# Shifted value rows copied inside SBUF instead of through DRAM, in an eight-core hybrid attention kernel

## The chip, the cores and the metric

The kernel runs as one program on the 8 NeuronCores of one Trainium2 chip. The cores work on their own queries and exchange nothing, so the run takes as long as its slowest core. Each core has TensorE (PE), VectorE (DVE), ScalarE (ACT), GpSimd (POOL), SyncE (SP), which here only issues DMAs, and 16 DMA engines. The metric is device microseconds per execution, as the median of the runs.

## The reference

One layer of a streaming encoder over 2064 tokens (16 meta tokens, 2048 frames) of width 1024. After an RMSNorm one projection feeds three head groups, and their gated outputs go through one output projection:

- A: sparse attention. Per query an indexer scores all keys, and the 256 best are attended to.
- B: sliding-window attention.
- C: stick-breaking attention with 8 heads of 64, which is the stage this change touches:

```python
z = einsum('bqhd,bshd->bhqs', qb, k) * D_HEAD ** -0.5
sp = where(causal, softplus(z), 0.0)
tail = cumsum(sp, axis=3, reverse=True)
a = exp(where(causal, z - tail, -inf))
return einsum('bhqs,bshd->bqhd', a, v)
```

With r the running product of sigmoid(-z), a weight is a difference of two neighbouring r. The kernel moves that difference over to the values: it multiplies r with (value of the key before minus value of this key), so every value row is needed once in its own place and once shifted by one key.

## The kernel before

**Stages.** `project_tokens` (to about 190 us) projects the core's own queries and the latents. `keys_and_choice` (to 408 us) computes the keys of C for all tokens, the indexer's scores with the search for the 256 best (mostly DVE), and the values of C for all tokens. `stick_breaking` (410 to 517 us) is attention C, then come the mixers A and B and the output projection. Each engine has its own list of instructions, in program order, and waits on semaphores; a wait holds all that stands behind it on its engine.

**Keys and tiles.** The 2064 keys lie in `TILES` = 17 tiles: tile 0 is the 16 meta tokens, tiles 1 to 16 have 128 keys. The values of tile c are one product of 24 matmuls (4 parts), copied out by ACT (L1081) to `value_place`. Products run on PE at 5.6 us a tile; the last `LATE` = 2 (tiles 15 and 16) are done inside `stick_breaking`, between its first scores.

**The shifted values.** `store` (L1035) writes tile c of the values, 256 KB, from SBUF to the DRAM tensor `v_c`. `previous_values(k)` (L963 to 975) loads the same rows shifted by one key from there into one of `PREVIOUS` = 4 buffers, tile k-1's last row included. It waits on SP for the store of tile k and for the difference k-4, which frees the buffer. In `store(c)`, SP issues the store of c and then the load of c-1; the loads of tiles 15 and 16 both come at the end of the last `late_store`. `difference(k)` (POOL, L981) subtracts in place once its load has landed. `v_last` (L1511) fetches the last key's row of each group from `v_c`.

**POOL's order.** Differences 0 to 14 (`range(TILES - LATE)`), then, in `stick_breaking`, the wait for the last product, the memset of `pT_meta` (L1532), and differences 15 and 16. `pT_meta` is the buffer into which ACT copies transposed meta-token columns (L1638, `copy_bank`); its rows past 16 must be zero, so the first such copy waits for the memset.

**Who needs what on PE.** In `stick_breaking` PE writes scores (L1561), transposes r (L1574) into two PSUM banks that ACT empties in order, and multiplies with the differences (L1587, `values`), which waits for the difference of its highest tile. Steps are (query group, head): (1,0), (1,1), (0,0), (0,1), (1,2), (1,3), ...; r of a step is transposed two steps later.

**SP's order near the seam** (`load_early`, with `store(c)`): tile 8: first queries; 9: keys of head 0; 10, 12: the choices are stored; 12: keys of head 1 and a tail piece; 13: 6 query loads; 14: the keys of `SPLIT_HEADS` = (2, 3) up to column `TAIL_FROM` = 1720, then 4 query loads. Then come stores and loads of tiles 15 and 16, head 3's last keys, `v_last`, the gate, keys of heads 4 to 7, and the mixer's loads, which first wait for difference 16.

Of the kernel before, what the change touches and what calls it, by code (L numbers as in the profile page):

```python
# [27 lines left out]
P = 128  # L28
# [119 lines left out]
def project_tokens(nc, ps, key_weights, t, h_hi, h_lo, plain, ki, qi, wi, key_raw, eye, scr, c_stored):  # L148
# [125 lines left out]
    with ExitStack() as ctx:  # L274
# [29 lines left out]
        g_in, eye_in, scale_in, zeroed = sem("g_in"), sem("eye_in"), sem("scale_in"), sem("zeroed")  # L304
        warm_set = sem("warm_set")
        x_in = [sem(f"x_in{i}") for i in range(2 * BATCH)]
# [66 lines left out]
        def _(sp):  # L373
            def load_batch(b):
                for tok in range(BATCH * b, BATCH * b + BATCH):
                    s = tok % (2 * BATCH)
                    if tok >= 2 * BATCH:
                        sp.wait_ge(tr_done, tok - 2 * BATCH + 1)
                    if tok < META:
                        sp.dma_start(xt[:, s, :], t["x_own"][P * tok:P * tok + P, :]).then_inc(x_in[s], 16)  # L380
                    elif tok == META:
                        sp.wait_ge(zeroed, 1)
                        sp.dma_start(xt[0:N_META, s, :], t["meta_tokens"]).then_inc(x_in[s], 16)
                    else:
                        a = P * X_ORDER[tok - META - 1]
                        sp.dma_start(xt[:, s, :], t["x"][a:a + P, :]).then_inc(x_in[s], 16)
# [177 lines left out]
        def _(act):  # L564

            act.wait_ge(warm_set, 1)
            nc.scalar.activation(ljunk[:, 0:1], warm[:], ACT.Sqrt)
            act.wait_ge(zeroed, 1)

# [113 lines left out]
        def _(dve):  # L683
# [7 lines left out]

            nc.vector.memset(warm[:], 1.0).then_inc(warm_set, 1)
            nc.vector.memset(xt[:, META, :], 0.0).then_inc(zeroed, 1)
# [122 lines left out]
SMALL = 256  # L816
PREVIOUS = 4
PREVIOUS_FROM = 5


LATE = 2

SPLIT_HEADS = (2, 3)
TAIL_HEAD = 2
TAIL_FROM = halves(*score_units(1)[-1])[1][1]


def keys_and_choice(nc, ctx, ps, key_weights, last_latents, t, h_hi, h_lo, plain, ki, qi, wi, w_raw, scr, c_stored, places, first_keys, early_in):
# [100 lines left out]
    dve_step, sel_ready, sel_st = sem("dve_step"), sem("sel_ready"), sem("sel_st")  # L929
    v_st = [sem(f"v_st{i}") for i in range(2)]  # L930
    previous_in = [sem(f"previous_in{i}") for i in range(PREVIOUS)]
    v_zero, v_done, row_read = sem("v_zero"), sem("v_done"), sem("row_read")
    meta_zeroed = sem("meta_zeroed")

# [28 lines left out]
    def previous_values(sp, k):  # L963

        if k == 0:
            sp.wait_ge(v_zero, 1)
        if k >= PREVIOUS:
            sp.wait_ge(v_done, k - PREVIOUS + 1)
        if k < PREVIOUS:
            sp.wait_ge(v_st[k % 2], 16 * ((PREVIOUS + 2 - k % 2) // 2))  # L970
        else:
            sp.wait_ge(v_st[k % 2], 16 * (k // 2 + 1))
        c0, n = key_tile(k)
        a = 1 if k == 0 else 0
        sp.dma_start(previous_place(k)[a:n], scr["v_c"][c0 + a - 1:c0 + n - 1, :]).then_inc(previous_in[k % PREVIOUS], 16)

    def difference(pool, k):
        pool.wait_ge(previous_in[k % PREVIOUS], 16 * (k // PREVIOUS + 1))
        v = value_place(plain, w_raw, k)
        previous = previous_place(k)[0:key_tile(k)[1]].rearrange("p (k n) -> p k n", k=4)  # L980
        nc.gpsimd.tensor_tensor(v, previous, v, ALU.subtract).then_inc(v_done, 1)  # L981
# [5 lines left out]
    def load_early(sp, k):  # L987

        if k == 7:
            sp.wait_ge(w_lo_done, len(tiles))  # L990
            sp.dma_start(early_in["hidden"], t["stick_hidden"]).then_inc(early_in["hidden_in"], 16)
        elif k == 8:
            sp.wait_ge(pe_unit, len(units))
            for g in (1, 0):
# [14 lines left out]
        elif k == 13:  # L1009
            sp.wait_ge(sel_st, 16 * GROUPS)  # L1010
            for m in range(1, HEADS // 2):
                load_query_pair(sp, scr["q_c"][1], early_in["queries"][1][m], m, early_in["q_in"][1][m])
        elif k == 14:
            for h in SPLIT_HEADS:
                load_stick_keys(sp, scr, h, h_hi[:, h, :], early_in["kc_in"][h], 0, TAIL_FROM)
            for m in (1, 2):
                load_query_pair(sp, scr["q_c"][0], early_in["queries"][0][m], m, early_in["q_in"][0][m])

    def store(sp, u):
        kind, m, c = prods[u]  # L1020
        sp.wait_ge(hi_out, u + 1)
        if kind == "k":
# [5 lines left out]
            return  # L1028
        c0, n = key_tile(c)
        if c == PREVIOUS_FROM:  # L1030
            for k in range(PREVIOUS):
                previous_values(sp, k)
        elif c == PREVIOUS_FROM + 1:
            previous_values(sp, PREVIOUS)
        sp.dma_start(scr["v_c"][c0:c0 + n, :].rearrange("p (k n) -> p k n", k=4),  # L1035
                     value_place(plain, w_raw, c)).then_inc(v_st[c % 2], 16)
        if c > PREVIOUS_FROM:
            previous_values(sp, c - 1)
        load_early(sp, c)
# [28 lines left out]
    def high_part(act, u):  # L1068
# [8 lines left out]
        else:  # L1077
            n = key_tile(c)[1]
            if c == 0:
                act.wait_ge(meta_zeroed, 1)  # L1080
            ins = nc.scalar.activation(value_place(plain, w_raw, c), bank[0:n].rearrange("p (k n) -> p k n", k=4), ACT.Copy)  # L1081
# [23 lines left out]
    def _(pool):  # L1105
# [21 lines left out]
        pool.wait_ge(w_lo_done, n + 1)  # L1127
        nc.gpsimd.memset(w_raw[:, 0:4, :], 0.0).then_inc(meta_zeroed, 1)

        pool.wait_ge(prod_done, KEY_PRODUCTS + PREVIOUS_FROM)  # L1130
        nc.gpsimd.memset(previous_place(0)[0:1], 0.0).then_inc(v_zero, 1)
        for k in range(TILES - LATE):
            difference(pool, k)
# [180 lines left out]
    def late_store(sp, n):  # L1314
        store(sp, len(prods) - LATE + n)
        if n == LATE - 1:
            previous_values(sp, TILES - 1)

# [20 lines left out]
    def wait_values_stored(engine):  # L1339

        for i in range(2):
            engine.wait_ge(v_st[i], 16 * ((TILES + 1 - i) // 2))

# [80 lines left out]
def stick_breaking(nc, ctx, block, ps, seam, t, h_hi, h_lo, plain, ki, key_raw, eye, y_c, scr, places, first_keys, early_in):  # L1424
# [44 lines left out]
    y_hi_done, y_lo_done = sem("y_hi_done"), sem("y_lo_done")  # L1469
    wuk_zero, next_in = sem("wuk_zero"), sem("next_in")  # L1470
    pT_zeroed = sem("pT_zeroed")

# [30 lines left out]
    def _(sp):  # L1503
# [5 lines left out]
        for g in range(GROUPS):  # L1509
            last = group_keys(g) - 1  # L1510
            sp.dma_start(v_last[:, g, :], scr["v_c"][last, :].rearrange("(m p) -> p m", p=P),  # L1511
                         allow_slow_non_contiguous=True).then_inc(vlast_in, 16)
# [6 lines left out]
        for after, dst, src in loads:  # L1519
            if after is not None:  # L1520
                sp.wait_ge(pe_unit, head_scored(after))
            if dst is None:
                sp.wait_ge(wuk_zero, 1)
            else:
# [5 lines left out]
    def _(pool):  # L1530
        seam.wait_products_made(pool)
        nc.gpsimd.memset(pT_meta[:], 0.0).then_inc(pT_zeroed, 1)  # L1532
        for n in range(LATE):
            seam.late_difference(pool, n)
# [8 lines left out]
        pool.wait_ge(pe_unit, head_scored(WUK_AFTER))  # L1543
        nc.gpsimd.memset(later["wuk"], 0.0).then_inc(wuk_zero, 1)
        for i in range(1, len(gates)):
# [3 lines left out]
    def _(pe):  # L1549
        def fill(u):  # L1550
# [4 lines left out]
            else:  # L1555
                seam.wait_scores_taken(pe)
            pe.wait_ge(kc_in[h], 64 if h in SPLIT_HEADS else 32)
            pe.wait_ge(q_in[g][h // 2], early_in["q_count"][g][h // 2])
# [823 lines left out]
def scratch(nc):  # L2382
# [10 lines left out]
    scr["k_c"] = dram("k_c", (2, HEADS, DH, NKEY))  # L2393
    scr["v_c"] = dram("v_c", (NKEY, HEADS * DH))
    scr["gate"] = dram("gate", (GROUPS, P, 12, P))
# [143 lines left out]
```

## Time and profile before

| | |
|---|---|
| runs | 695.69, 696.84 and 720.43 us; median 696.84 |
| profiled execution | 698.26 us |
| its slowest core, core 1 | span 696.4 us (the next 693.5, the fastest 686.7) |
| PE busy | 623.3 us, 90% |
| DVE, ACT, POOL busy | 61%, 49%, 16% |
| HBM read, written | 66.18 MB, 22.50 MB |

The span runs from a core's first to its last instruction; 1.9 us of the profiled time lie around it. Positions below are us from the span's start on core 1. Granted clock 1.00 is TensorE at 2.4 GHz, 0.50 at 1.2 GHz. A DMA share of 1 means that all 16 DMA engines were busy.

### The profile page before, as it was taken

How to read it: one execution, taken by the hardware profiler on the slowest of the kernel's cores; microseconds unless marked ns; L12 is line 12 of the kernel's file. 1: busy time of each engine (PE TensorE's matmuls, PEld its weight loads, DVE VectorE, ACT ScalarE, POOL GpSimd, SP SyncE). 2: the span in 40 equal slices, each digit the busy share in tenths (PEclk: the TensorE clock that was granted, in tenths of full speed). 3: DMA queues.
4: the chain of work that ended last, by engine and by line, in shares of the span. 5: the costliest groups of instructions: out<-in, count | busy, mean ns of one | idle time of the engine just before them, and what ended most of it. 6: DMA issues, size and time to landing. Idle time of an engine off the chain costs nothing. (4 is left out here: it accounts for less than half of the span.)

```text
span 696.4 us, 11570 instructions; the slowest of 8 cores (686.7 to 696.4 us)
## 1 busy us (share of the span) xinstructions
PE 623.3 (90%) x4427; PEld 556.5 (80%) x4427; DVE 423.2 (61%) x710; ACT 343.3 (49%) x658; POOL 110.1 (16%) x95
## 2 busy tenths in 40 slices
PE   2967999997789999999999996889978989999795
PEld 1867999997788899997788885777766878898674
DVE  4662575547744745799999965286755454434345
ACT  4442655646655644144453123556655746566233
POOL 0231131210002110112004521220042321000000
PEclk9989899999999999999999998899998999999999
DMA  8989866633324261223225679999501200000071
GB/s 223 264 220 218 240 191 218 190 98 114 115 95 142 64 164 62 90 76 104 76 76 177 173 189 241 196 273 237 145 4 30 91 23 11 1 2 1 1 303 61
DMA packets 82516, 90.49 MB, mean 130 GB/s; under 512 B 9007, under 2 KB 69999, under 8 KB 81310
## 3 DMA queue, kind: packets, MB, share of 16 engines
q1 hardware_dynamic: 80046, 82.85, 43.0%
q0 software_dynamic: 2416, 6.91, 3.2%
q8 instruction: 36, 0.59, 0.4%
q14 instruction: 18, 0.15, 0.1%
HBM read 66.18 MB, written 22.50 MB: 127 GB/s over the span
## 5 line engine op out<-in xcount | busy, mean ns | idle before, releaser
L134 PE MATMUL first_ps<-h_hi,key_weights 128*128 128x416 f32 (+1 forms) x320 | 87.4, 355 | 2.4 <-PEq L274 1.9
L1061 PE MATMUL first_ps<-key_weights,h_hi 128*128 128x512 f32 (+1 forms) x272 | 85.3, 395 | 0.2 <-DVE m_stage L1288 0.2
L508 PE MATMUL first_ps<-h_hi 128*128 128x256 f32 (+1 forms) x240 | 72.4, 302 | 8.0 <-DVE p_stage L730 5.6
L508 PE MATMUL first_ps<-h_lo,h_hi 128*128 128x256 f32 (+1 forms) x240 | 70.5, 294 | 0.0
L508 PE MATMUL first_ps<-h_hi,h_lo 128*128 128x256 f32 (+1 forms) x240 | 70.0, 292 | 0.0
L1671 DVE TENSOR_TENSOR_SCAN m_rem<-m_rem,key_raw 128x1024 f32<-128x1024 f32 x16 | 36.6, 2287 | 42.3 <-ACT m_rem L1624 42.3
L134 PEld LDWEIGHTS first_ps<-h_hi,key_weights 128*128 128x128 f32 x320 | 59.7, 191 | 3.2 <-issue 2.9
L1061 PEld LDWEIGHTS first_ps<-key_weights,h_hi 128*128 128x128 f32 (+1 forms) x272 | 49.4, 183 | 13.8 <-issue 0.7
L1241 DVE TENSOR_SCALAR_CACHE_REDUCE plain_ki<-plain_first_keys,m_small 128x2064 f16<-128x2064 f32 x24 | 56.5, 2355 | 0.0
L134 PE MATMUL first_ps<-h_lo,key_weights 128*128 128x416 f32 (+1 forms) x160 | 56.5, 353 | 0.0
L508 PEld LDWEIGHTS first_ps<-h_hi 128*128 128x128 f32 x240 | 47.8, 199 | 9.0 <-issue 6.2
L1175 ACT ACTIVATE plain_qi<-m_row,m_small 128x1040 uint8<-128x1040 f32 x24 | 27.9, 1163 | 54.3 <-DVE m_small L1232 46.0
L1061 PE MATMUL first_ps<-key_weights,h_lo 128*128 128x512 f32 (+1 forms) x136 | 53.4, 392 | 0.0
L508 PEld LDWEIGHTS first_ps<-h_hi,h_lo 128*128 128x128 f32 x240 | 47.9, 199 | 0.0
L508 PEld LDWEIGHTS first_ps<-h_lo,h_hi 128*128 128x128 f32 x240 | 47.5, 198 | 0.0
L1574 PE MATMUL first_ps<-eye,m_rem 128*128 128x128 f32 (+1 forms) x208 | 31.9, 285 | 15.7 <-ACT m_pT_meta L1638 8.7
L1981 PE MATMUL mixed_ps<-h_lo,a_qa 128*128 128x344 f32 (+1 forms) x240 | 43.6, 320 | 0.1
L2119 ACT ACTIVATE a_pT<-mixed_ps 128x512 f32<-128x512 f32 (+1 forms) x56 | 31.1, 595 | 24.9 <-PE mixed_ps L2016 17.0
L1574 PEld LDWEIGHTS first_ps<-eye,m_rem 128*128 128x128 f32 (+1 forms) x208 | 23.7, 141 | 19.9 <-ACT m_pT_meta L1638 9.5
L1170 ACT ACTIVATE first_ps<-first_ps 128x688 f32<-128x688 f32 (+1 forms) x40 | 26.9, 672 | 24.5 <-PE first_ps L1150 23.8
L527 PE MATMUL first_ps<-p_lat_hi,h_hi 128*128 128x192 f32 (+1 forms) x136 | 37.5, 276 | 1.6 <-ACT p_latr L633 1.6
L1981 PEld LDWEIGHTS mixed_ps<-h_lo,a_qa 128*128 128x128 f32 x240 | 34.8, 188 | 4.0 <-issue 1.9
(267 smaller groups left out, 1417.6 us busy)
## 6 DMA issues: line engine op xcount, KB each, us to landing
p_xt<-in_x SPq DMA_DIRECT2D x16, 512.0 KB, 6.8
plain_h_hi<-in_w_own SPq DMA_DIRECT2D x15, 512.0 KB, 6.8
plain_h_lo<-in_w_own SPq DMA_DIRECT2D x15, 512.0 KB, 7.3
s_k_c<-m_stage SPq DMA_DIRECT2D x32, 208.0 KB, 2.3
h_hi<-s_k_c SPq DMA_DIRECT2D x8, 516.0 KB, 13.9
key_raw<-in_w_key SPq DMA_DIRECT2D x8, 512.0 KB, 3.8
s_v_c<-plain_h_lo SPq DMA_DIRECT2D x16, 256.0 KB, 4.1
plain_h_lo<-s_v_c SPq DMA_DIRECT2D x16, 256.0 KB, 4.1
```

The source lines that it names most:

```text
L134: ins = nc.tensor.matmul(bank[:, 0:c1 - c0], w, h, start=k == 0 and j == 0, stop=k == KT - 1 and j == 2, skip_group_check=True)
L508: ins = nc.tensor.matmul(out, w, h, start=k == 0 and j == 0, stop=k == KT - 1 and j == 2)
L527: ins = nc.tensor.matmul(latent_bank(j), h, w, start=d == 0 and i == 0, stop=d == KT - 1 and i == 2)
L1061: ins = nc.tensor.matmul(out, h, w, start=k == 0 and j == 0, stop=k == KT - 1 and j == 2, skip_group_check=True)
L1170: nc.scalar.activation(slot(n), slot(n), ACT.Relu).then_inc(act_unit, 1)
L1175: nc.scalar.activation(junk, row(0), ACT.Sign, scale=-1.0, bias=mids[:, 0, k:k + 1], accum_out=up[:, 0, k:k + 1]).then_inc(counted, 1)
L1241: chain(nc.vector.tensor_scalar(order, row(1), mids[:, 1, k:k + 1], None, ALU.is_ge, ALU.add, accum_out=up[:, 1, k:k + 1]))
L1574: ins = nc.tensor.transpose(bank[0:n, P * i:P * i + P], rem[w % REMS][:, c0:c0 + n], eye[:])
L1671: nc.vector.tensor_tensor_scan(upper[:, ::-1], upper[:, ::-1], hidden[:, ::-1], 1.0, ALU.mult, ALU.max).then_inc(upper_done, 1)
L1981: ins = nc.tensor.matmul(scores_of(u)[:, half, :], qa[:, x, h, q], ca[:, c, a:b], start=j == 0, stop=j == 2)
L2119: nc.scalar.activation(turned(b)[0:n, 0:w], ps[0:n, 4 + b % T_BANKS, 0:w], ACT.Copy).then_inc(act_T, 1)
```

## The change

- The values no longer go to DRAM. SP copies rows 0 to 111 and rows 112 to 126 of a tile inside SBUF, one partition further, in two DMAs. Only the last row of a tile (2 KB) goes to a small DRAM tensor `v_row` and comes back into row 0 of the next tile's buffer.
- In `store(c)` SP issues the row store of c, the two copies of c itself (no longer of c-1), and the row load of c-1, which waits until row c-1 has been stored. A difference waits for the copies, the row, and the store of its own last row.
- POOL does differences 0 to 13 in the first block and 14 to 16 behind the memset of `pT_meta`.
- Keys of heads 2 and 3 come in three pieces: columns 0 to 1039 with tile 8 (`FIRST_PIECE` = 1040), 1040 to 1719 with tile 14, and the tail as before.
- Some semaphores are merged (`zeroed`, `v_zero`, `pT_zeroed`), which adds a wait of DVE and two of POOL on their own memsets.

```diff
-        if k == 0:
-            sp.wait_ge(v_zero, 1)
         if k >= PREVIOUS:
             sp.wait_ge(v_done, k - PREVIOUS + 1)
-        if k < PREVIOUS:
-            sp.wait_ge(v_st[k % 2], 16 * ((PREVIOUS + 2 - k % 2) // 2))
-        else:
-            sp.wait_ge(v_st[k % 2], 16 * (k // 2 + 1))
-        c0, n = key_tile(k)
-        a = 1 if k == 0 else 0
-        sp.dma_start(previous_place(k)[a:n], scr["v_c"][c0 + a - 1:c0 + n - 1, :]).then_inc(previous_in[k % PREVIOUS], 16)
+        rows, place = value_place(plain, w_raw, k), previous_place(k)
+        n = key_tile(k)[1]
+        for a, b in [(0, n - 1)] if k == 0 else [(0, SHIFTED), (SHIFTED, n - 1)]:
+            sp.dma_start(place[a + 1:b + 1].rearrange("p (k n) -> p k n", k=4), rows[a:b]).then_inc(previous_in[k % PREVIOUS], 16)
+
+    def store_last_row(sp, k):
+        n = key_tile(k)[1]
+        sp.dma_start(scr["v_row"][k:k + 1].rearrange("a (k n) -> a k n", k=4),
+                     value_place(plain, w_raw, k)[n - 1:n]).then_inc(row_st[k % 2], 16)
+
+    def wait_row_stored(engine, k):
+        last = max(k, PREVIOUS_FROM - (PREVIOUS_FROM - k) % 2)
+        engine.wait_ge(row_st[k % 2], 16 * (last // 2 + 1))
+
+    def load_last_row(sp, k):
+        wait_row_stored(sp, k)
+        sp.dma_start(previous_place(k + 1)[0:1], scr["v_row"][k:k + 1]).then_inc(row_in[k % PREVIOUS], 16)
 
     def difference(pool, k):
-        pool.wait_ge(previous_in[k % PREVIOUS], 16 * (k // PREVIOUS + 1))
+        pool.wait_ge(previous_in[k % PREVIOUS], 32 * (k // PREVIOUS + 1) - (16 if k % PREVIOUS == 0 else 0))
+        if k == 0:
+            pool.wait_ge(v_zero, 2)
+        else:
+            pool.wait_ge(row_in[(k - 1) % PREVIOUS], 16 * ((k - 1) // PREVIOUS + 1))
+        wait_row_stored(pool, k)
...
         elif k == 8:
+            wait_keys_stored(sp)
+            for h in SPLIT_HEADS:
+                load_stick_keys(sp, scr, h, h_hi[:, h, :], early_in["kc_in"][h], 0, FIRST_PIECE)
             sp.wait_ge(pe_unit, len(units))
...
         elif k == 14:
             for h in SPLIT_HEADS:
-                load_stick_keys(sp, scr, h, h_hi[:, h, :], early_in["kc_in"][h], 0, TAIL_FROM)
+                load_stick_keys(sp, scr, h, h_hi[:, h, :], early_in["kc_in"][h], FIRST_PIECE, TAIL_FROM)
...
-        c0, n = key_tile(c)
-        if c == PREVIOUS_FROM:
-            for k in range(PREVIOUS):
-                previous_values(sp, k)
-        elif c == PREVIOUS_FROM + 1:
-            previous_values(sp, PREVIOUS)
-        sp.dma_start(scr["v_c"][c0:c0 + n, :].rearrange("p (k n) -> p k n", k=4),
-                     value_place(plain, w_raw, c)).then_inc(v_st[c % 2], 16)
-        if c > PREVIOUS_FROM:
-            previous_values(sp, c - 1)
+        store_last_row(sp, c)
+        for k in {PREVIOUS_FROM: range(PREVIOUS), PREVIOUS_FROM + 1: range(PREVIOUS, c + 1)}.get(c, (c, )) if c >= PREVIOUS_FROM else ():
+            previous_values(sp, k)
+            if k >= 1:
+                load_last_row(sp, k - 1)
         load_early(sp, c)
...
-        nc.gpsimd.memset(w_raw[:, 0:4, :], 0.0).then_inc(meta_zeroed, 1)
+        nc.gpsimd.memset(w_raw[:, 0:4, :], 0.0).then_inc(v_zero, 1)
+        pool.wait_ge(v_zero, 1)
...
-        for k in range(TILES - LATE):
+        for k in range(TILES - LATE - 1):
             difference(pool, k)
...
-        if n == LATE - 1:
-            previous_values(sp, TILES - 1)
...
-            last = group_keys(g) - 1
-            sp.dma_start(v_last[:, g, :], scr["v_c"][last, :].rearrange("(m p) -> p m", p=P),
+            sp.dma_start(v_last[:, g, :], scr["v_row"][group_keys(g) // P].rearrange("(m p) -> p m", p=P),
                          allow_slow_non_contiguous=True).then_inc(vlast_in, 16)
...
-        for n in range(LATE):
+        for n in range(-1, LATE):
             seam.late_difference(pool, n)
...
-            pe.wait_ge(kc_in[h], 64 if h in SPLIT_HEADS else 32)
+            pe.wait_ge(kc_in[h], 96 if h in SPLIT_HEADS else 32)
```

## Rows read from the trace of the kernel before

**Rows 1.** Head of the page: span of the slowest core
```profile
span 696.4 us, 11570 instructions; the slowest of 8 cores (686.7 to 696.4 us)
```

**Rows 2.** Core 1 in 4 us windows: busy by engine, TensorE clock, DMA share, GB/s
```profile
432.00:436.00 4.00, 0.00 (x0) 0.00 (x0) 0.00 (x0) 0.00 (x0) 0.16 (x1) 0.50 0.84 234
...
440.00:444.00 4.00, 4.00 (x43) 3.49 (x42) 0.00 (x0) 1.58 (x3) 1.27 (x1) 0.78 0.99 221
```

**Rows 3.** TensorE's waits, 400 to 450 us: core 1, then core 2
```profile
PE first_ps L1574 <- ACT m_pT_meta L1638: 8.7, 1, 8.7
...
PE first_ps L1574 <- ACT m_pT_meta L1638: 7.0, 1, 7.0
```

**Rows 4.** TensorE's timeline, core 1: start, length, instruction, [idle before it, releaser]
```profile
428.43 0.66 PE L1574 MATMUL first_ps<-eye,m_rem 128*128 128x128 f32 x4 [0.21 <-ACT m_pT L1638]
437.77 1.11 PE L1574 MATMUL first_ps<-eye,m_rem 128*128 128x128 f32 x4 [8.68 <-ACT m_pT_meta L1638]
438.53 1.22 PE L1561 MATMUL first_ps<-ki,h_hi 128*128 128x260 f32 x4
...
441.38 2.11 PE L1587 MATMUL first_ps<-m_pT,plain_h_lo 128*64 128x128 f32 x32
...
445.23 0.90 PE L1561 MATMUL first_ps<-h_hi,qi 128*128 128x344 f32 x4
...
461.21 0.72 PE L1561 MATMUL first_ps<-h_hi 128*128 128x260 f32 x4
...
467.00 0.90 PE L1561 MATMUL first_ps<-h_hi,qi 128*128 128x344 f32 x4
```

**Rows 5.** ScalarE's timeline, core 1
```profile
425.33 0.60 ACT L1081 ACTIVATE plain_h_lo<-first_ps 128x512 f32<-128x512 f32 x1 [3.42 <-PE first_ps L1061]
...
428.22 0.66 ACT L1624 ACTIVATE m_rem<-first_ps 128x520 f32<-128x520 f32 x1
437.45 0.27 ACT L1638 ACTIVATE m_pT_meta<-first_ps 16x128 f32<-16x128 f32 x1 [8.57 <-POOL m_pT_meta L1532]
```

**Rows 6.** GpSimd's timeline, core 1
```profile
424.25 1.29 POOL L981 TENSOR_TENSOR plain_h_lo<-plain_h_lo 128x512 f32<-128x512 f32 x1 [3.85 <-DMA plain_h_lo<-s_v_c]
435.84 1.26 POOL L981 TENSOR_TENSOR plain_h_lo<-plain_h_lo 128x512 f32<-128x512 f32 x1 [10.30 <-DMA plain_h_lo<-s_v_c]
437.04 0.31 POOL L1532 MEMSET m_pT_meta<- 128x256 f32 x1
...
441.72 1.27 POOL L981 TENSOR_TENSOR plain_h_lo<-plain_h_lo 128x512 f32<-128x512 f32 x1 [2.04 <-DMA plain_h_lo<-s_v_c]
```

**Rows 7.** DMA issues on SyncE's queue, core 1 (length: issuing, not landing)
```profile
408.06 0.32 SPq L985 DMA_DIRECT2D s_sel<-plain_qi  x1
...
418.44 2.39 SPq L1404 DMA_DIRECT2D h_hi<-s_k_c  x4
420.87 2.53 SPq L102 DMA_DIRECT2D h_hi<-s_q_c  x4
423.44 2.37 SPq L1035 DMA_DIRECT2D s_v_c<-plain_h_lo  x1
425.91 1.03 SPq L975 DMA_DIRECT2D plain_h_lo<-s_v_c  x1
...
434.31 2.51 SPq L975 DMA_DIRECT2D plain_h_lo<-s_v_c  x2
...
441.05 4.94 SPq L1404 DMA_DIRECT2D h_hi<-s_k_c  x8
```

**Rows 8.** Part 6 of the page and the DMA view: count, KB each, us to landing
```profile
s_v_c<-plain_h_lo SPq DMA_DIRECT2D x16, 256.0 KB, 4.1
...
ki<-p_cst SPq DMA_DIRECT2D x16, 64.0 KB, 2.0
...
c_v_last<-s_v_c SPq DMA_DIRECT2D x2, 2.0 KB, 3.9
```

**Rows 9.** All 36 DMAs that write or read the DRAM tensor v_c: us to landing
```profile
DMA to landing us min/median/max: 1.6/4.0/10.8
```

More of the change, by code:

```diff
@@ L304, in project_tokens @@
         g_in, eye_in, scale_in, zeroed = sem("g_in"), sem("eye_in"), sem("scale_in"), sem("zeroed")
-        warm_set = sem("warm_set")
         x_in = [sem(f"x_in{i}") for i in range(2 * BATCH)]
@@ L381, in load_batch @@
                     elif tok == META:
-                        sp.wait_ge(zeroed, 1)
+                        sp.wait_ge(zeroed, 2)
                         sp.dma_start(xt[0:N_META, s, :], t["meta_tokens"]).then_inc(x_in[s], 16)
@@ L564, in _ @@
         def _(act):
-            act.wait_ge(warm_set, 1)
+            act.wait_ge(zeroed, 1)
             nc.scalar.activation(ljunk[:, 0:1], warm[:], ACT.Sqrt)
-            act.wait_ge(zeroed, 1)
+            act.wait_ge(zeroed, 2)
             def squares(b):
@@ L690, in chain @@
                 dve.wait_ge(dve_step, done[0])
-            nc.vector.memset(warm[:], 1.0).then_inc(warm_set, 1)
+            nc.vector.memset(warm[:], 1.0).then_inc(zeroed, 1)
+            dve.wait_ge(zeroed, 1)
             nc.vector.memset(xt[:, META, :], 0.0).then_inc(zeroed, 1)
@@ L817 @@
 PREVIOUS = 4
+SHIFTED = 112
 PREVIOUS_FROM = 5
@@ L824 @@
 TAIL_HEAD = 2
+FIRST_PIECE = key_tile(9)[0]
 TAIL_FROM = halves(*score_units(1)[-1])[1][1]
@@ L929, in keys_and_choice @@
     dve_step, sel_ready, sel_st = sem("dve_step"), sem("sel_ready"), sem("sel_st")
-    v_st = [sem(f"v_st{i}") for i in range(2)]
+    row_in = [sem(f"row_in{i}") for i in range(PREVIOUS)]
+    row_st = [sem(f"row_st{i}") for i in range(2)]
     previous_in = [sem(f"previous_in{i}") for i in range(PREVIOUS)]
     v_zero, v_done, row_read = sem("v_zero"), sem("v_done"), sem("row_read")
-    meta_zeroed = sem("meta_zeroed")
     block = ctx.enter_context(nc.Block())
@@ L963, in previous_values, with difference @@
     def previous_values(sp, k):
-        if k == 0:
-            sp.wait_ge(v_zero, 1)
         if k >= PREVIOUS:
             sp.wait_ge(v_done, k - PREVIOUS + 1)
-        if k < PREVIOUS:
-            sp.wait_ge(v_st[k % 2], 16 * ((PREVIOUS + 2 - k % 2) // 2))
-        else:
-            sp.wait_ge(v_st[k % 2], 16 * (k // 2 + 1))
-        c0, n = key_tile(k)
-        a = 1 if k == 0 else 0
-        sp.dma_start(previous_place(k)[a:n], scr["v_c"][c0 + a - 1:c0 + n - 1, :]).then_inc(previous_in[k % PREVIOUS], 16)
-    def difference(pool, k):
-        pool.wait_ge(previous_in[k % PREVIOUS], 16 * (k // PREVIOUS + 1))
+        rows, place = value_place(plain, w_raw, k), previous_place(k)
[12 more added lines that the diff above has]
+        sp.dma_start(previous_place(k + 1)[0:1], scr["v_row"][k:k + 1]).then_inc(row_in[k % PREVIOUS], 16)
+    def difference(pool, k):
+        pool.wait_ge(previous_in[k % PREVIOUS], 32 * (k // PREVIOUS + 1) - (16 if k % PREVIOUS == 0 else 0))
+        if k == 0:
+            pool.wait_ge(v_zero, 2)
+        else:
+            pool.wait_ge(row_in[(k - 1) % PREVIOUS], 16 * ((k - 1) // PREVIOUS + 1))
+        wait_row_stored(pool, k)
         v = value_place(plain, w_raw, k)
@@ L1079, in high_part @@
             if c == 0:
-                act.wait_ge(meta_zeroed, 1)
+                act.wait_ge(v_zero, 1)
             ins = nc.scalar.activation(value_place(plain, w_raw, c), bank[0:n].rearrange("p (k n) -> p k n", k=4), ACT.Copy)
@@ L1341, in wait_values_stored @@
         for i in range(2):
-            engine.wait_ge(v_st[i], 16 * ((TILES + 1 - i) // 2))
+            engine.wait_ge(row_st[i], 16 * ((TILES + 1 - i) // 2))
     return block, Seam(late_product, late_high_part, late_store, late_difference, wait_scores_taken, wait_choice_made, wait_keys_stored,
@@ L1469, in stick_breaking @@
     y_hi_done, y_lo_done = sem("y_hi_done"), sem("y_lo_done")
-    wuk_zero, next_in = sem("wuk_zero"), sem("next_in")
-    pT_zeroed = sem("pT_zeroed")
+    pT_zeroed, next_in = sem("pT_zeroed"), sem("next_in")
     def head_scored(h):
@@ L1522, in _ @@
             if dst is None:
-                sp.wait_ge(wuk_zero, 1)
+                sp.wait_ge(pT_zeroed, 2)
             else:
@@ L1543, in _ @@
         pool.wait_ge(pe_unit, head_scored(WUK_AFTER))
-        nc.gpsimd.memset(later["wuk"], 0.0).then_inc(wuk_zero, 1)
+        pool.wait_ge(pT_zeroed, 1)
+        nc.gpsimd.memset(later["wuk"], 0.0).then_inc(pT_zeroed, 1)
         for i in range(1, len(gates)):
@@ L2393, in scratch @@
     scr["k_c"] = dram("k_c", (2, HEADS, DH, NKEY))
-    scr["v_c"] = dram("v_c", (NKEY, HEADS * DH))
+    scr["v_row"] = dram("v_row", (TILES, HEADS * DH))
     scr["gate"] = dram("gate", (GROUPS, P, 12, P))
```

## The prediction

> **What bounds the kernel now.** I first read the head of the page: the slowest core, core 1, spans 696.4 us [rows 1]. The profiled execution took 698.26 us, 1.9 more, and stands 1.42 over the median of 696.84. TensorE is busy for 90% of the span, so the change can only gain where TensorE stands idle, or runs at the lower clock, near the values of C. The four-microsecond windows around the change show one such place: from 432 to 436 us no engine but GpSimd (0.16 us) does anything, the granted clock is 0.50 (1.2 GHz), and the DMA engines are 84% busy [rows 2]. Everything waits for a transfer.
>
> The waits name the chain. TensorE waits 8.7 us on core 1 for a ScalarE copy into `pT_meta`; core 2 has the shortest such wait, 7.0, and all eight lie between the two or within 0.1 of them [rows 3]. That copy stands at 437.45 after 8.57 us of waiting for GpSimd's memset [rows 5]. The memset itself takes 0.31 us and needs nothing but the last product, whose copy ScalarE began at 425.33. It stands at 437.04 because difference 14 stands ahead of it on GpSimd, and that waited 10.30 us, to 435.84, for its shifted rows [rows 5, 6]. These were asked for at 425.91, behind four key loads, four query loads and a store that alone kept the queue 2.37 us [rows 7].
>
> So the wait for a memset is really a wait for a full DMA queue. From 408.06 to 425.91 SP put about 5.8 MB on it (sizes from the shapes: the choice 0.26, head 1's keys 1.06 and tail 0.17, ten query loads 1.28, three stores and two loads of value tiles 1.28, heads 2 and 3 four times 64 x 1720 x 4 bytes, 1.76). The load of tile 15, which waits for the last of these stores, could be issued at 434.31 [rows 7], 26.2 us after the first: 0.22 MB per us.
>
> **The memset freed from difference 14.** GpSimd then reaches it after difference 13, which ended before 425.6 even now [rows 6], and after the last product, near 425.3 [rows 5]. It ends by 426. The next holder is ScalarE itself, busy until 428.22 + 0.66 = 428.88 [rows 5]; its meta copy then ends near 429.15. TensorE's last transposes before the gap end at 428.43 + 0.66 = 429.1 [rows 4]. The next ones start near 429.3 instead of 437.77: **8.4 us**. What is left of the gap is about 0.2.
>
> **The clock.** After the gap TensorE runs at half clock for about 4 us; the window at 440 shows a mean of 0.78 [rows 2]. Upper bound: 4 us at half clock hold 2 us of work, so 2.0 gained. For the value I compare one piece of the program at both levels: from the second score fill of a (0, odd head) step to the first fill of the next step it takes 445.23 - 438.53 = 6.7 us behind the gap, and 467.00 - 461.21 = 5.8 two heads later: 0.9. The transposes before that fill add 0.76 - 0.4 = 0.4 (start to start 437.77 to 438.53, against half of it at full clock) [rows 4]. **1.3 us**, between 0.9 and 2.0.
>
> **Values off DRAM.** Per tile this removes a 256 KB store and a 256 KB load and adds 224 + 30 KB of copies, a 2 KB store and a 2 KB load. The trace has one kind of copy inside SBUF, the 64 KB pieces into `ki`: 2.0 us to landing; a 256 KB value store has 4.1 at the median, most of it under load [rows 8]. So an on-chip tile costs between 2.0 and 4.1 alone; I take the store's, being nearest in bytes and run length. It is hidden for tiles up to 14, since the copy is issued with its own tile, one product (5.6 us) sooner than the load was, and nobody but the differences waits.
>
> **SP's queue.** Tiles 13 and 14 each issue four DMAs where there were two. At 0.60 us an issue (2.39 for four) [rows 7] that is 2.4 us, less about 1 for the waits on stores that go. The key loads at tile 14 start near 419.5 instead of 418.44 and the queries end near 424.5. Then: row store 15 at 424.8, copies 15 to 426, row load 14 to 426.6, row store 16, copies 16 to 428.4, row load 15 at 428.5, which must find row 15 stored. Behind a late row stand head 3's tail, the gate, the keys of heads 4 to 7 and the mixer's loads, all in SP's order. As planned they move from 434.31 to about 429 and the keys from 441.05 to about 434 [rows 7], 5 to 7 us sooner, while their use moves by 9 to 10. TensorE never waited for these keys (its long waits in this stretch are those of [rows 3]) and head 4 is first used at 467.00 [rows 4], 26 us after its issue, so this costs nothing.
>
> **Keys of heads 2 and 3 in three pieces.** 1.06 MB leave the crowded stretch for tile 8, six products (33 us) sooner, where TensorE runs on products and no key is due. The cost there is four issues, 2.4 us, ahead of queries that are first used in `stick_breaking`, two tiles of products before the last: hidden; without that cover it would be 2.4 us. In the crowded stretch the queue carries up to row store 15: 5.8 - 1.28 (value stores and loads) + 0.5 (copies 13 and 14) - 1.06 = 4.0 MB, at 0.22 MB per us 18 us, so it is empty near 426, hardly after the row is issued. That is why I expect row 15 stored by 428.
>
> **What is late next: difference 16.** `values` needs it for the last quarter of its first 32 matmuls: 441.38 + 3/4 x 2.11 = 443.0 now [rows 4], which is just when difference 16 ends now, 441.72 + 1.27 [rows 6]. Moved by 8.4 + 0.9 or so, TensorE wants it at 433.7. It needs row 15: issued at 428.5, with 3.9 us for a 2 KB DMA [rows 8] it lands at 432.4, and the difference ends at 433.7, no earlier than wanted. A 2 KB load can land in 1.6 (the shortest on this tensor) or in 10.8 (the longest) [rows 9]: 431.4 to 440.6. I take 3.9, and 0.3 us of new wait.
> Here the Trainium skill speaks against the change: SBUF — State Buffer, "The DMA setup-cost knee", gives every transfer a fixed cost of about 2 us however small. Two in series are 4 us where one load of the whole tile paid it once. An estimate from that page: 424.8 + 2, then 428.5 + 2 + 1.3 = 431.8, no wait at all. The shortest landing here is 1.6, roughly the page's figure; under load the rows say more.
>
> The merged semaphores order an engine behind its own short memsets: nothing.
>
> **The sum.** 8.4 + 1.3 - 0.3 = 9.4 us. Behind the stage the loads are released by TensorE's own progress, so all of it reaches the end. Core 1 was the slowest by 2.9 us and its wait is among the longest; the shortest wait, core 2's, is 1.7 us shorter [rows 3], so none overtakes it. 698.26 - 9.4 = 688.9 for such an execution, less 1.42: **687.4 us** as a median. With gains of 8 to 10.7 (8.7 + 2.0) it is 686.1 to 688.8, and with the scatter of the runs (695.7 to 698.3) 684.5 to 690.
>
> **Rivals.**
> *The wait moves to difference 16* (0.17). The queue stays as full as now, because small DMAs use it badly or the copies are slow. Row 15, issued at 424.8, then takes the 8.4 us of the present store (425.9 to 434.3) [rows 7] and is there at 433.2; the load adds 3.9, the difference 1.3: 438.4. TensorE stands 4.7 us in `values`, and about 1 us of clock is paid again: gain about 3.7, 693. Between, 690 to 693. For it: DMA share 0.84 to 0.99 [rows 2]. Against: 1.8 MB less to move.
> *Two trips in series through a queue that got worse* (0.04), the one that ends slower. If both trips of row 15 take the 10.8 us of the slowest v_c transfer [rows 9], it lands at 424.8 + 21.6 = 446.4 and difference 16 ends at 447.7, 4.7 us later than now. TensorE has only changed the place of its wait, for 14 us, and the keys behind SP's wait on row 15 slide too: slower by 4 to 6, 701 to 703. It decides from difference 16 later than 443.0, that is, from trips of 8.4 us each.
> *No effect* (0.04): the memset is still late, since difference 13 now waits for copy 13 and row 12. It would have to be 11 us later than now; 697.
> *More than the gap* (0.04): 8 MB less HBM traffic also speeds the first 120 us of other DMA-bound work. But none of the value traffic lies there. Under 683.
>
> **Chances.** The forecast 0.71, the rivals as given. Two per cent, about what a measurement of this kernel can tell from no change, are 13.9 us: 682.9 to 710.8. All but the last rival lie within; none reaches 710.8, and I leave 0.02 of the ending on the slower side for one that does: faster by over 2% 0.04, within 0.94, slower 0.02. The range takes in the forecast's and the first rival: 684.3 to 693.
>
> **What would show it.** In the changed profile: GpSimd's memset near 426 ahead of difference 14; TensorE's wait for the meta copy below 1 us; granted clock 1.00 from 428 to 444; row 15 stored before SP asks for it at 428 to 429; difference 16 ending at 433 to 434; no wait in L1587. A wait of TensorE on GpSimd's L981 above 2 us makes the number wrong towards 693, a clock that falls elsewhere by as much, and so does a wait for the keys of heads 2 to 4.

## The result and the profile after

The changed kernel was profiled in an execution of 687.83 us, against 698.26 of the kernel before. The ratio of the two kernels' times is **0.9867, with a 95% interval of 0.9833 to 0.9902** (9.3 us of 696.8 by the ratio). Measured again beside other variants it was 0.9909, 0.9878 to 0.994. The medians over all executions are 699.15 and 708.63 us: in two of four executions of each kernel the cores of one die ran at a lower clock, so these medians stand 11 to 12 us above the executions that the ratio compares (687.83 and 688.28 after, 695.69 and 696.84 before).

The slowest core is now core 3. The head of its page answers to [rows 1]:

```profile
span 686.1 us, 11612 instructions; the slowest of 8 cores (674.4 to 686.1 us)
...
HBM read 61.99 MB, written 18.30 MB: 117 GB/s over the span
```

HBM traffic fell by 8.4 MB. The four-microsecond windows of core 3 (time, length, busy of PE, PEld, DVE, ACT, POOL, then clock, DMA share, GB/s) answer to [rows 2]:

```profile
424.00:428.00 4.00, 3.79 (x33) 3.22 (x33) 2.25 (x1) 3.83 (x9) 0.57 (x1) 1.00 0.68 162
428.00:432.00 4.00, 4.00 (x56) 3.44 (x53) 1.18 (x3) 1.47 (x4) 1.83 (x2) 1.00 0.26 69
432.00:436.00 4.00, 2.67 (x32) 2.27 (x31) 2.47 (x2) 1.44 (x3) 2.46 (x1) 1.00 0.54 110
```

The window in which nothing ran is gone. The clock stays at 1.00 (2.4 GHz), and the DMA engines, full before, are busy 26% from 428 to 432 us. TensorE's timeline and its waits answer to [rows 3, 4]. Core 3 reaches this place 3.2 us sooner than core 1 did before, so distances are to be compared, not positions:

```profile
409.47 0.90 PE L1575 MATMUL first_ps<-first_keys,qi 128*128 128x344 f32 x4
...
425.27 1.23 PE L1588 MATMUL first_ps<-eye,m_rem 128*128 128x128 f32 x8 [0.21 <-ACT m_pT L1652]
426.25 0.73 PE L1575 MATMUL first_ps<-ki,h_hi 128*128 128x260 f32 x4
...
427.79 1.97 PE L1601 MATMUL first_ps<-m_pT,plain_h_lo 128*64 128x128 f32 x32
...
430.48 1.09 PE L1601 MATMUL first_ps<-m_pT,plain_h_lo 128*64 128x128 f32 x16
431.50 0.90 PE L1575 MATMUL first_ps<-h_hi,qi 128*128 128x344 f32 x4
...
434.60 1.09 PE L1601 MATMUL first_ps<-m_pT,plain_h_lo 128*64 128x128 f32 x16 [1.33 <-POOL plain_h_lo L999]
...
454.65 0.90 PE L1575 MATMUL first_ps<-h_hi,qi 128*128 128x344 f32 x4
```

```profile
PE first_ps L1601 <- POOL plain_h_lo L999: 1.3, 1, 1.3
```

The transposes that stood apart by 8.68 us are one row of eight at 425.27, with no gap inside. A wait of 1.3 us has appeared in front of the `values` group at 434.60. It is on cores 3 and 6; the other six have no wait on GpSimd. ScalarE and GpSimd, core 3, answer to [rows 5, 6]:

```profile
422.17 0.60 ACT L1097 ACTIVATE plain_h_lo<-first_ps 128x512 f32<-128x512 f32 x1 [3.42 <-PE first_ps L1077]
...
425.06 0.66 ACT L1638 ACTIVATE m_rem<-first_ps 128x520 f32<-128x520 f32 x1
425.54 0.25 ACT L1652 ACTIVATE m_pT_meta<-first_ps 16x128 f32<-16x128 f32 x1
```

```profile
422.19 0.31 POOL L1545 MEMSET m_pT_meta<- 128x256 f32 x1 [4.51 <-PE first_ps L1077]
422.46 2.10 POOL L999 TENSOR_TENSOR plain_h_lo<-plain_h_lo 128x512 f32<-128x512 f32 x1
429.26 1.28 POOL L999 TENSOR_TENSOR plain_h_lo<-plain_h_lo 128x512 f32<-128x512 f32 x1 [4.69 <-DMA plain_h_lo<-plain_h_lo]
431.45 3.01 POOL L999 TENSOR_TENSOR plain_h_lo<-plain_h_lo 128x512 f32<-128x512 f32 x1 [0.91 <-DMA plain_h_lo<-plain_h_lo]
```

The memset starts 0.02 us after ScalarE's copy of the last product instead of 11.7. SyncE's issues, core 3, answer to [rows 7], and the view of its DMAs (KB each, us to landing) to [rows 8]:

```profile
406.50 0.35 SPq L1003 DMA_DIRECT2D s_sel<-plain_qi  x1
...
419.06 2.38 SPq L1419 DMA_DIRECT2D h_hi<-s_k_c  x4
...
424.06 0.68 SPq L977 DMA_DIRECT2D s_v_row<-plain_h_lo  x1
424.79 1.59 SPq L972 DMA_DIRECT2D plain_h_lo<-plain_h_lo  x2
...
427.69 1.57 SPq L972 DMA_DIRECT2D plain_h_lo<-plain_h_lo  x2
429.31 0.50 SPq L988 DMA_DIRECT2D plain_h_lo<-s_v_row  x1
...
434.08 5.76 SPq L1419 DMA_DIRECT2D h_hi<-s_k_c  x8
```

```profile
plain_h_lo<-plain_h_lo SPq DMA_DIRECT2D x16, 224.0 KB, 2.7
...
plain_h_lo<-plain_h_lo SPq DMA_DIRECT2D x16, 30.0 KB, 2.6
```

**Two stretches of TensorE carry the comparisons below.** The first runs from the second fill of step (1,0), 409.47 here, to the first fill of head 4, 454.65: 45.18 us, against 467.00 - 412.79 = 54.21 on core 1 before. Over the eight cores it took 52.2 to 54.5 us before (median 54.0), and 43.6 on six cores and 45.0 and 45.2 on the two that wait. The second stretch runs from there to the mixer's first product: 52.8 on all cores before, 52.8 to 53.7 after.

### The profile page after: what moved, and what is told of

Read it like the earlier page. It is cut to its first block and busy times, and to the rows that moved or that the text cites. A ratio compares the mean times of both kernels' runs of the same rounds, so it can differ in the third digit from the quotient of the medians.

```text
span 686.1 us, 11612 instructions; the slowest of 8 cores (674.4 to 686.1 us)
## 1 busy us (share of the span) xinstructions
PE 622.0 (91%) x4427; PEld 555.9 (81%) x4427; DVE 422.9 (62%) x710; ACT 342.9 (50%) x658; POOL 106.5 (16%) x95
## 5 line engine op out<-in xcount | busy, mean ns | idle before, releaser
L1192 ACT ACTIVATE plain_qi<-m_row,m_small 128x1040 uint8<-128x1040 f32 x24 | 27.9, 1163 | 52.2 <-DVE m_small L1249 43.9
L1125 POOL TENSOR_TENSOR key_weights<-key_raw,key_weights 128x1024 fp32r<-128x1024 f32 x6 | 14.5, 2424 | 145.9 <-ACT key_weights L1183 145.9
L526 PE MATMUL first_ps<-p_lat_hi,h_lo 128*128 128x192 f32 (+1 forms) x136 | 37.2, 273 | 0.0
```

The source lines that it names most:

```text
L526: ins = nc.tensor.matmul(latent_bank(j), h, w, start=d == 0 and i == 0, stop=d == KT - 1 and i == 2)
L1125: nc.gpsimd.tensor_tensor(key_weights[:, n % 4, 1], w_raw[:], key_weights[:, n % 4, 0].bitcast(F32), ALU.subtract).then_inc(w_lo_done, 1)
L1192: nc.scalar.activation(junk, row(0), ACT.Sign, scale=-1.0, bias=mids[:, 0, k:k + 1], accum_out=up[:, 0, k:k + 1]).then_inc(counted, 1)
```

## The experiments

**The parts of the change, one and two at a time.** The change has three main parts: GpSimd's order (memset before difference 14), the key pieces, the copies on chip. (The merged semaphores come with the copies; no run takes them apart.) The first experiment is the kernel before with the order alone.

```diff
-        for k in range(TILES - LATE):
+        for k in range(TILES - LATE - 1):
...
-        for n in range(LATE):
+        for n in range(-1, LATE):
```

> The kernel before with one part of the change: GpSimd does differences 14 to 16 behind the memset of pT_meta. Theory (the stall is a queue of two waits, the memset and then difference 16): memset near 426, TensorE's 8.7 us wait for the meta copy gone, but difference 16 still ends near 443 while TensorE wants it at 433.7, so it waits about 9 us in L1587 instead; gain 0 to 1 us, ratio 0.998 to 1.000. Rival (the place of the memset is what the change gains by): gain 8 to 10 us, ratio 0.987.

Ratio 0.9965 (0.9937 to 0.9992): about 2.4 us faster. The wait for the meta copy is gone on all cores and a wait on difference 16 has taken its place, on core 4 the longest:

```profile
PE first_ps L1587 <- POOL plain_h_lo L981: 6.2, 1, 6.2
```

The mechanism is the theory's, its size is not: the waits are 2.5 to 6.2 us, not 9, and the first stretch takes 50.2 us at the median. The second stretch grows on two cores, to 54.3 and 54.7 us; on both ScalarE waits there for a load of gates, 2.0 and 2.2 us, which comes back below. The rival, that the memset's place is the gain, falls.

The second is the kernel before with the key pieces alone.

```diff
         elif k == 8:
+            wait_keys_stored(sp)
+            for h in SPLIT_HEADS:
+                load_stick_keys(sp, scr, h, h_hi[:, h, :], early_in["kc_in"][h], 0, FIRST_PIECE)
...
-                load_stick_keys(sp, scr, h, h_hi[:, h, :], early_in["kc_in"][h], 0, TAIL_FROM)
+                load_stick_keys(sp, scr, h, h_hi[:, h, :], early_in["kc_in"][h], FIRST_PIECE, TAIL_FROM)
...
```

> The kernel before with one part of the change: keys of heads 2 and 3 in three pieces. Theory: 1.06 MB less in the crowded stretch at 0.22 MB per us lets the store of tile 15 land 4.8 us sooner, so difference 14 and the memset come 4 to 5 us sooner and the wait for the meta copy falls from 8.7 to about 4 us; gain 4 to 6 us, ratio 0.992 to 0.994. Rival (queue volume plays no part, only the path through DRAM): gain under 1 us.

No ratio comes out of its executions; the profiled one took 692.76 us beside 692.57 to 700.07 of the kernel before. The trace answers: the wait for the meta copy is 3.8 us on four cores, 4.1, 1.6 and 1.1 on three and absent on one; core 0:

```profile
PE first_ps L1578 <- ACT m_pT_meta L1642: 3.8, 1, 3.8
```

1.06 MB moved away shorten the wait by 4.4 us at the median core, near the 4.8 that the queue's 0.22 MB per us gives. Stretch one: 49.0 at the median.

Third, the copies on chip alone (the changed kernel without the pieces and with GpSimd's old order).

> The change without the key pieces and with GpSimd's old order: the values alone go on chip. Theory: copy 14 is issued before the key loads of tile 14 instead of behind them, so difference 14 is done by 426, the memset comes in time and the gap closes without the new order; row 15 is stored behind 1.06 MB more and difference 16 ends near 436, so TensorE waits 2 to 3 us in L1587; gain 6 to 8 us, ratio 0.989 to 0.991. Rival (the reordered memset is needed): the wait for the meta copy stays above 5 us, gain under 4 us.

Ratio 0.9889 (0.9797 to 0.998). No core waits for the meta copy; difference 16 is waited for 1.9 to 3.5 us, 2.5 to 2.6 on six:

```profile
PE first_ps L1598 <- POOL plain_h_lo L999: 2.6, 1, 2.6
```

Both halves of the theory came true: copies that are issued ahead of the key loads free the memset without any new order, and the row, which goes out to DRAM and back behind 1.06 MB more of key loads, is what TensorE still waits for. Stretch one: 47.8.

Fourth, on-chip copies with the pieces, old order.

> The changed kernel with GpSimd's old order (difference 14 ahead of the memset). Theory: with copies issued early the order is worth nothing; difference 14 is ready when the last product ends, so the memset comes within 1.5 us of its new place and nobody waits; ratio as the whole change, 0.986 to 0.988. Rival (the order is needed): a wait for the meta copy of 4 us or more and a ratio above 0.992.

Ratio 0.9863 (0.971 to 1.0017); the interval is wide, the trace is not: stretch one is 43.6 to 44.0 us on all eight cores, with no wait on the meta copy or a difference. In this stretch the order is worth nothing once the copies are on chip and the keys come in pieces.

Fifth, the order and the pieces, the values still through DRAM.

> The kernel before with GpSimd's new order and with the key pieces; the values still go through DRAM. Theory (two waits in a row, the memset and difference 16, each with its time on the queue): the order takes the first wait away and 1.06 MB less on the queue brings difference 16 to 7 to 8 us after the last transposes of the gap, just when TensorE wants it; no wait above 1.5 us, ratio 0.986 to 0.989, as the whole change. Rival (the on-chip copy is the part that counts): ratio 0.992 or more, with a wait on difference 16 of 3 us or more.

No ratio comes out of its executions either; the profiled one took 688.43 us beside 694.08 to 696.35 of the kernel before. Stretch one: 45.0 at the median, 43.6 to 47.2; TensorE waits for difference 16 on five cores, 1.3 us on three, 1.6 and 2.5 on two. So the two parts that touch no byte of `v_c` bring stretch one from 54.0 to 45.0, and the copies on chip, which give the change its title, add 1.4 us to that at the median and up to 3.6 on one core. The claimed bound of 1.5 us for every wait was missed on two cores.

**What holds difference 16.** The sixth takes the changed kernel and moves two pairs of query loads of tile 14 behind row load 15 on SP's queue.

```diff
-            for m in (1, 2):
-                load_query_pair(sp, scr["q_c"][0], early_in["queries"][0][m], m, early_in["q_in"][0][m])
...
-        load_query_pair(sp, scr["q_c"][0], queries[0][3], 3, q_in[0][3])
+        for m in (1, 2, 3):
+            load_query_pair(sp, scr["q_c"][0], queries[0][m], m, q_in[0][m])
```

> The changed kernel with the four query loads of tile 14 behind row load 15 on SP's queue. Theory: row store 15, copies 15 and 16 and row load 15 are issued 2.5 us sooner, difference 16 ends about 2 us sooner, and the 1.3 us that TensorE waits for it on two cores of the changed kernel go; against the changed kernel 0 to 1.3 us faster, ratio to before 0.985 to 0.987. Rival (difference 16 is held by something else): the wait stays.

> The changed kernel once more, beside the others of this call. Both theories expect the ratio of the first measurement, 0.9867.

Stretch one is 43.6 on all eight cores, so something in SP's order held the difference. The moved loads are 2.5 us of issuing and also 0.5 MB on the queue, and the edit alone does not part the two; the traces speak for the issuing. Row load 15 was issued 22.8 us after the choice on core 3 of the changed kernel, with SyncE's issues back to back and no wait among them, and 20.1 us after it on core 6 here; difference 16 then began 2.1 and 1.7 us later. The changed kernel, measured again beside it, has 45.0 and 45.7 on the two cores that wait 1.3 us, as in its first profile. But the ratios are 0.99 (0.9872 to 0.9929) for the variant, where 0.985 to 0.987 was expected, and 0.9909 (0.9878 to 0.994) for the changed kernel, above its first 0.9867 with an interval that overlaps the first: nothing of the 1.3 us is seen in the time. In the profiled execution the second stretch says why. On core 6, the slowest, it takes 58.6 us where 52.8 is the rule (54.6 and 54.7 on two others). ScalarE and TensorE of core 6:

```profile
499.51 1.06 ACT L1627 ACTIVATE plain_first_keys<-plain_h_hi 128x1024 f32<-128x1024 f32 x1 [5.42 <-DMA plain_h_hi<-s_gate]
```

```profile
501.10 2.46 PE L1587 MATMUL first_ps<-eye,m_rem 128*16 128x128 f32 x9 [4.40 <-ACT m_pT L1651]
```

ScalarE stands 5.42 us before a gate's sigmoid until the 1 MB gate load has landed, and TensorE's transposes stand behind it for 4.40. SyncE, the same core:

```profile
475.12 3.21 SPq L1538 DMA_DIRECT2D plain_h_hi<-s_q_a  x1
478.37 1.96 SPq L1538 DMA_DIRECT2D plain_h_hi<-in_w_uk  x2
...
486.13 3.84 SPq L1538 DMA_DIRECT2D h_hi<-s_k_b  x6
490.01 2.75 SPq L1538 DMA_DIRECT2D plain_h_hi<-s_v_b  x3
...
493.28 0.43 SPq L1538 DMA_DIRECT2D plain_h_hi<-s_gate  x1
```

The gate load is issued 18.2 us after the load of `s_q_a`, and SyncE is issuing all this time. It was the same before the change (17.4 to 18.4 us on the eight cores), when ScalarE came to the sigmoid 9.4 us or more after the issue. In the changed kernel it comes 5.8 to 8.0 us after it, and waits 0.36 us on core 3; in the fourth experiment core 4 waits 3.39.

What differs is where this row of issues starts. SyncE before on core 1, then after on core 3:

```profile
480.00 3.17 SPq L1526 DMA_DIRECT2D plain_h_hi<-s_q_a  x1
...
497.78 0.43 SPq L1526 DMA_DIRECT2D plain_h_hi<-s_gate  x1
```

```profile
472.79 3.12 SPq L1539 DMA_DIRECT2D plain_h_hi<-s_q_a  x1
...
490.93 0.43 SPq L1539 DMA_DIRECT2D plain_h_hi<-s_gate  x1
```

The load of `s_q_a` waits in the program for TensorE's last score of head 3. On core 3 that one ended at 453.6, 19 us earlier, so TensorE did not hold the load. SyncE stood in the load of `s_q_b` before it from 442.60 to 466.19, behind the keys of heads 4 to 7, with the DMA engines full (share 0.99 to 1.03 from 440 to 468 us); the loads of `distance` and `s_sel` just ahead of it took 27 to 29 us to land. From the first of these keys to the gate load SyncE takes 55.5 to 58.5 us on the eight cores before the change and 54.4 to 58.0 after it. So the gate load comes sooner only by as much as the keys do (441.05 to 434.08, and 497.78 to 490.93: 7 us), while ScalarE is ready for it 12 us sooner (509.02 to 496.77). A full queue and SyncE's issuing both stand in these 55 us; the ninth experiment below takes away a part of the issuing.

**The eighth** asks what the cut of a tile's copy into 112 and 15 rows is for.

```diff
-        for a, b in [(0, n - 1)] if k == 0 else [(0, SHIFTED), (SHIFTED, n - 1)]:
+        for a, b in [(0, n - 1)]:
...
-        pool.wait_ge(previous_in[k % PREVIOUS], 32 * (k // PREVIOUS + 1) - (16 if k % PREVIOUS == 0 else 0))
+        pool.wait_ge(previous_in[k % PREVIOUS], 16 * (k // PREVIOUS + 1))
```

> The changed kernel with rows 0 to 126 of a tile copied in one DMA instead of 112 and 15. If a DMA is cut over as many engines as divide its rows (16 for 112, 15 for 15, 1 for 127), 254 KB go through one DMA engine: where 16 engines land a tile in 2.7 us, one needs 10 to 40, more than the 5.6 us between two tiles, so the copies fall behind from tile to tile; the differences end 60 us or more later than now and the kernel takes 740 us or more. Rival (the cut only saves or costs an issue): within 3 us of the changed kernel.

Its one execution took 849.93 us, 162 more than the changed kernel. GpSimd, slowest core:

```profile
415.82 1.26 POOL L999 TENSOR_TENSOR plain_h_lo<-plain_h_lo 128x512 f32<-128x512 f32 x1 [10.75 <-DMA plain_h_lo<-plain_h_lo]
429.02 1.26 POOL L999 TENSOR_TENSOR plain_h_lo<-plain_h_lo 128x512 f32<-128x512 f32 x1 [11.94 <-DMA plain_h_lo<-plain_h_lo]
440.93 1.26 POOL L999 TENSOR_TENSOR plain_h_lo<-plain_h_lo 128x512 f32<-128x512 f32 x1 [10.65 <-DMA plain_h_lo<-plain_h_lo]
```

```profile
420.00:440.00 20.00, 0.00 (x0) 0.00 (x0) 0.00 (x0) 0.00 (x0) 1.26 (x1) 0.50 0.07 21
```

A difference is ready only every 12 to 13 us, TensorE stands still at 1.2 GHz, and the DMA engines are busy 7%: about one of sixteen. The Trainium skill (DMA: Bandwidth & Descriptors, "Why a DMA increments its semaphore by 16 and not by 1") says that a DMA is cut over the largest number of engines, up to 16, that divides both sides' slowest dimension, and that 127 partitions get one engine. The trace agrees, with 254 KB in some 12.6 us where 224 KB took 2.7.

**The next limit, tested.** The ninth is the changed kernel with the gate load issued ahead of the eighteen pieces of attention B's keys and values; the tenth has this and the sixth's move; the eleventh is the kernel before with the gate load early.

```diff
+    loads.append((5, at["gate"], scr["gate"][:, :, 0:8, :].rearrange("g p c q -> p g c q")))
     after = 4
     for g in range(GROUPS):
...
     loads.append((after, at["wuv"], t["w_uv"]))
-    loads.append((5, at["gate"], scr["gate"][:, :, 0:8, :].rearrange("g p c q -> p g c q")))
```

> The changed kernel with the 1 MB gate load issued before the twelve key and six value pieces of attention B instead of behind them. In the changed kernel that load lands as ScalarE reaches its sigmoid or later: 0.4 us of wait on one core, 3.4 and 5.4 us on single cores of two variants. Theory (with TensorE 10 us ahead, SyncE's 18 us of issuing between the query load and the gate load is the next limit): the gate is issued 12 us sooner and no core waits for it; from the fill of head 4 to the mixer's first product every core takes 52.8 us; the time falls 0 to 2 us under the changed kernel, ratio to before 0.984 to 0.990. Rival (the wait is the DMA queue's and not SyncE's): the wait on the gate stays, or the loads put behind it become late in its place and the mixer starts later.

> The changed kernel with both moves: four query loads of tile 14 behind row load 15, and the gate load early. Theory: no wait on a difference, none on the gate, 43.6 and 52.8 us in the two stretches on every core; the fastest of all, ratio to before 0.983 to 0.988, 1 to 3 us under the changed kernel. Rival (the end is set by something behind the stage): the ratio of the changed kernel, 0.987 to 0.991.

> The kernel before with the gate load early. Theory: there it landed 4 to 6 us before its use, so nothing waits for it and the time stays, ratio 0.997 to 1.003. Rival (the gate load's place matters by itself): 1 us or more faster.

| kernel | ratio to before, interval | stretch one, us | stretch two, us |
|---|---|---|---|
| change, first and again | 0.9867 (0.9833 to 0.9902), 0.9909 (0.9878 to 0.994) | 43.6 to 45.7 | 52.8 to 53.7 |
| ninth, gate early | 0.985 (0.981 to 0.9889) | 43.6 to 45.1 | 52.8 on all cores |
| tenth, both moves | 0.9839 (0.9809 to 0.9869) | 43.6 on all cores | 52.8 on six, 53.4 and 53.6 |
| eleventh, before, gate early | 1.0006 (0.998 to 1.0033) | 52.1 to 54.6 | 52.8 to 53.1 |

The gate wait is gone, and up to the mixer's first product nothing became late for it. The control shows that the gate's place was worth nothing before: it is a limit that comes up once TensorE is ahead, on two cores already with the order alone (first experiment). The tenth kernel has the lowest ratio of all, and its gain over the kernel before is clear of noise. Against the changed kernel its interval lies below that of the second measurement and overlaps the first, so its lead of 2 to 5 us is likely but not certain; the ninth's interval overlaps both. In the tenth, two cores still lose 0.6 and 0.7 us in stretch two; the cause stays open.

## Why the prediction was right and wrong

**The time: the scatter was mis-sized.** 687.4 us was forecast as a median and 684.3 to 693.0 as the range; the median of the executions is 699.15, outside. The step that failed is the last term of the range, the scatter of the runs. I took it as 695.7 to 698.3, 2.6 us wide, though one of the three runs on record stood at 720.43. The four executions of the changed kernel took 687.83, 688.28, 710.02 and 713.05 us, 25 us apart, and the kernel before took 695.69 to 750.81; the two above 710 carry the median out of the range. What lifts an execution by over 20 us is no term of the sum, and the range made no room for it.

The gain itself was sized well: the forecast ratio, 687.4 / 696.84 = 0.9865, lies in the first interval and 0.0013 under the second. Part of this is luck. Stretch one fell by 10.4 us at the median of the cores but by 9.0 between the slowest ones (54.21 to 45.18), and stretch two gave back up to 0.8; the terms below were off in both directions.

**The memset freed from difference 14: right.** 8.4 us forecast, 8.68 gone; the row of eight transposes has no gap at all. The chain behind it was also right: GpSimd's memset, ScalarE's meta copy at the end of its queue (425.06 + 0.66, then 425.54), TensorE. What the step did not see is that the new order isn't what frees it. The fourth experiment has the old order and no wait; copies issued with their own tile are enough, or, as the fifth shows, the order with the pieces.

**The clock: too small.** The term was 1.3 us, between 0.9 and 2.0. Stretch one fell from 54.21 us on core 1 to the 43.6 of a core that doesn't wait, by 10.6; without the gap of 8.68 there remain 1.9, near my upper end of half of the 4 us at 1.2 GHz. For the full-clock length of the piece behind the gap I took the piece two heads later, 5.8 us, which holds a short wait on ScalarE of its own; in the changed kernel the piece itself, 426.25 to 431.50, takes 5.25. With that, 6.7 - 5.25 + 0.4 gives 1.85.

**SP's queue: late by 2.4 us.** From the issue of the choice to row load 15 I had 428.5 - 408.1 = 20.4 us; it took 429.31 - 406.50 = 22.8. A row store, priced at 0.3, takes 0.68; the two copies 1.59 and not 1.2. Another 1.6 us come from TensorE, which on core 3 reached the transposes 18.8 us after the choice was issued, where core 1 had taken 20.4; so against the transposes the row load came 4.0 us late. The row itself landed faster than its 3.9 us: difference 16 began at 431.45, at most 2.1 us after the load was issued, on a queue that had nearly run empty (share 0.26). The Trainium skill (SBUF — State Buffer, "The DMA setup-cost knee") gives every transfer a fixed cost of about 2 us; the trace agrees here.

**Difference 16: right by errors that cancel.** It took 3.01 us and not 1.27, as it ran beside VectorE's scan; on core 1, where no scan ran beside it, it took 1.28:

```profile
431.11 2.29 DVE L1685 TENSOR_TENSOR_SCAN m_rem<-m_rem,key_raw 128x1024 f32<-128x1024 f32 x1 [2.78 <-ACT m_rem L1638]
```

The Trainium skill (SBUF — State Buffer, "Who interferes with whom") has a VectorE instruction with two SBUF inputs contend with a GpSimd instruction that reads SBUF; this scan reads `m_rem` and `key_raw`, and difference 16 was 2.4 times as long as without it. The trace agrees.

TensorE also wants it later than I read. I took the last quarter of the first 32 records in L1587 for tiles 13 to 16. The changed trace shows the wait in front of the second row of 16, at 434.60 - 1.33 = 433.27, which is 8.0 us after the transposes at 425.27. My 433.7 was 5.3 after the same transposes at 428.43. Late by 4 and wanted later by 3, the wait is 1.3 us on two cores and none on six, where I had 0.3. The same misreading is about 3 of the 9 us expected in the first experiment, which became 2.5 to 6.2.

**"All of it reaches the end": wrong.** The reason given was that the loads behind the stage are released by TensorE's own progress. They are not: `s_q_a` went out 19 us after TensorE had released it, and the gate load stood in the same row of issues, 55 us behind the keys of heads 4 to 7. I moved these keys rightly, to 434, and found them early enough, but did not follow the loads behind them. With TensorE 10 us ahead the gate became the next limit: 0.4 us in the changed kernel's profile, up to 5.4 in its variants. The eleventh experiment shows it was none before.

**The rivals.** The wait that moves to difference 16 came true in a mild form only, 1.3 us; it is the whole story of the first experiment. (Its sum takes the forecast's wait of 0.3 us off beside the 4.7 that contain it: the gain would be 4.0 and not 3.7.) The queue did not get worse: row 15 was back at most 7.4 us after its store was issued at 424.06, sooner than one store of the whole tile had landed before (8.4). HBM traffic by itself brought nothing that the traces show: the first 400 us are as long as before (TensorE reaches the first stretch at 406.0 us at the median before, 406.5 after).

## What to carry to other kernels

A wait on a tiny instruction is often a wait on what stands ahead of it in its engine's order; follow it to the transfer at its end, then ask which second wait is queued directly behind the first, since removing one alone (first experiment) gives back most of the gain. On a full DMA queue, position and bytes ahead decide: 1.06 MB of key loads issued six tiles sooner brought stretch one from 54.0 to 49.0 us, nearly as much as the copies on chip alone (47.8). And when a critical engine moves ahead, list what was only just in time and does not move with it, here a load that hangs on another engine's row of issues.

## What the runs showed of the hardware

- A one-row store in four pieces costs SyncE 0.68 us to issue, more than a store of 128 rows (0.52 to 0.60 where the queue was not full).
- With the DMA engines full a single issue takes longer: of the four 512 KB loads of `s_q_b` the first took 0.61 us, the third and fourth 3.96 and 2.55 (core 3).
- 127 rows in one DMA run on about one engine (DMA share 0.07), 20 GB/s; 112 and 15 rows land in 2.7 and 2.6 us.
- GpSimd's subtraction of 128 x 512 numbers takes 1.27 us alone and 3.01 beside a VectorE scan with two SBUF inputs.
